# Low halves of the input projection's weights: one VectorE operation per slot in place of four on GpSimd

## The diff under test

In slots 0 to 10 GpSimd no longer makes the low half; only in the last slot (s = 11) it still makes the one of the slot after, and waits until VectorE's are done. VectorE makes the low half of slot s+1's weights in slot s (s = 1 to 11) in one operation of 128x2048, after `gla_step(l, 4s)`, the copy of the token group and `row_at(l, 4s)`, and before `gla_step(l, 4s + 1)`.

```diff
@@ gpsimd, in_proj
                     w = l * PROJ + s + 2
                     for q in range(4 * s, 4 * s + 3):
                         gla_step(l, q)
-                    if 4 * s + 3 == LEVELS_AT + 1:
-                        gla_step(l, 4 * s + 3)
-                    low(w + 1, w % 2, raw_of(w))
-                    if 4 * s + 3 != LEVELS_AT + 1:
-                        gla_step(l, 4 * s + 3)
+                    if s == IN_SLOTS - 1:
+                        gp.wait_ge(sem("lo_ready"), w)
+                        low(w + 1, w % 2, raw_of(w))
+                    gla_step(l, 4 * s + 3)
@@ vector, in_proj
                             if (s, m) not in FEAT_OF:
                                 tokens(l, s, m)
                         row_at(l, q)
+                        if m == 0 and s > 0:
+                            w = l * PROJ + s + 1
+                            dve.wait_ge(sem("hi_ready"), w + 1)
+                            dve.wait_ge(sem("lo_ready"), w)
+                            v.tensor_tensor(w_lo[w % 2][:], raw_of(w)[:], w_hi[w % 2][:].bitcast(F32),
+                                            ALU.subtract).then_inc(sem("lo_ready"), 1)
                         gla_step(l, q + 1)
                         row_at(l, q + 1)
```

## The computation

```python
h = rms_norm(x, p['g_norm1']) * (1.0 + sc1) + sh1
hc = rms_norm(xc, p['g_norm1']) * (1.0 + sc1c) + sh1c
z = jnp.split(h @ p['w_in'], offs, axis=-1)
zc = jnp.split(hc @ p['w_in'], offs, axis=-1)
o_a, oc_a = mixer_global_gqa(z[0:3], zc[0:3], p, cos, sin, ctx_out)
o_b, oc_b = mixer_window_gqa(z[3:6], zc[3:6], p, cos, sin, ctx_out)
o_c, oc_c = mixer_gla(z[6:11], zc[6:11], p)
o_d, oc_d = mixer_mlstm(z[11:17], zc[11:17], p)
```

## The kernel as it stood

| | |
|---|---|
| time, median of 3 runs | 1745.42 us (1744.97 to 1747.95) |
| profiled execution | 1744.71 us, span 1742.9 us |
| TensorE matmul busy | 1670.3 us, 96% |
| VectorE busy | 1154.1 us, 66% |
| ScalarE busy | 866.4 us, 50% |
| GpSimd busy | 276.8 us, 16% |
| GpSimd `w_lo` (L895) | 124 operations, 177.3 us, mean 1459 ns |
| VectorE busy, 1060 to 1100 us | 37.89 of 40 us |
| TensorE busy, 1100 to 1180 us | 76.82 of 80 us |

### One profiled run, no edit

How to read it: one execution, slowest core, us unless ns; L and a number is a source line. 1 busy time by engine, 2 the same in 40 slices (tenths; PEclk the granted TensorE clock), 3 DMA queues, 4 the chain that set the end, 5 groups by cost and what they waited for, 6 DMA issues and landing times.

```text
span 1742.9 us, 29052 instructions
## 1 busy us (share of the span) xinstructions
PE 1670.3 (96%) x11814; PEld 1483.0 (85%) x11814; DVE 1154.1 (66%) x1536; ACT 866.4 (50%) x1402; POOL 276.8 (16%) x216
## 2 busy tenths in 40 slices
PE   6999999989999999999999989999999999999998
PEld 4789898768879999999999969879777788989896
DVE  5475646667449886986986967754766594747462
ACT  5433325656228555546545663323665382717261
POOL 0333641402200000000000033452312300000000
PEclk9999999999999999999999999999999999999999
DMA  9541112200356457267276033232300374727151
GB/s 389 161 170 47 53 49 106 98 2 2 145 169 239 172 205 314 74 256 286 72 301 241 24 114 125 75 108 85 134 1 2 123 277 156 272 90 293 70 194 49
DMA packets 45457, 250.28 MB, mean 144 GB/s; under 512 B 5998, under 2 KB 7452, under 8 KB 26652
## 3 DMA queue, kind: packets, MB, share of 16 engines
q1 hardware_dynamic: 43420, 245.49, 38.0%
q10 hardware_dynamic: 1920, 3.15, 0.5%
HBM read 218.73 MB, written 26.74 MB: 141 GB/s over the span
## 4 chain that ended last, share of the span: by engine, by line
PE 56%; DVE 9%; ACT 5%; issue 3%; DMA 1%; POOL 1%; ACTq 0%; DVEq 0%; SPq 0%
PE ps L3654 20%; PE ps L3617 10%; PE ps L3573 7%; PE ps L3125 6%; PE ps L3325 3%; PE ps L3532 1%; PE ps L3378 1%; PE ps L3034 1%; ACT op_hi L1629 1%; DMA raw<-w_modl 1%; DVE w_lo L2729 1%; POOL w_lo L895 1%; ACT h_mlp L1111 1%; ACT w_hi L1605 1%; ACT x_add L1645 1%
## 5 line engine op out<-in xcount | busy, mean ns | idle before, releaser
L895 POOL TENSOR_TENSOR w_lo<-raw,w_hi 128x512 fp32r<-128x512 f32 x124 | 177.3, 1459 | 903.6 <-ACT w_hi L1049 881.9
L3654 PE MATMUL ps<-op_hi,w_hi 128*128 128x384 f32 x880 | 298.4, 339 | 5.9 <-ACT x_add L1645 2.5
L3654 PE MATMUL ps<-op_hi,w_lo 128*128 128x384 f32 x880 | 295.6, 336 | 0.0
L3654 PE MATMUL ps<-op_lo,w_hi 128*128 128x384 f32 x880 | 295.6, 336 | 0.0
L3654 PEld LDWEIGHTS ps<-op_hi,w_hi 128*128 128x128 f32 x880 | 165.2, 188 | 13.5 <-issue 7.5
L3654 PEld LDWEIGHTS ps<-op_lo,w_hi 128*128 128x128 f32 x880 | 165.3, 188 | 0.0
L3654 PEld LDWEIGHTS ps<-op_hi,w_lo 128*128 128x128 f32 x880 | 165.2, 188 | 0.0
L1605 ACT ACTIVATE w_hi<-raw 128x1024 fp32r<-128x1024 f32 x96 | 101.9, 1065 | 124.7 <-PE ps L3654 63.8
L1519 ACT ACTIVATE w_hi<-raw 128x1024 fp32r<-128x1024 f32 x80 | 82.7, 1053 | 141.1 <-PE ps L3617 120.6
L3325 PE MATMUL ps<-w_hi,h_hi 128*128 128x256 f32 x448 | 131.4, 293 | 0.0
L2729 DVE TENSOR_TENSOR w_lo<-raw,w_hi 128x1024 fp32r<-128x1024 f32 x96 | 116.2, 1218 | 22.2 <-ACT w_hi L1605 22.1
(11 more groups left out here) (414 smaller groups left out, 3961.5 us busy)
## 6 DMA issues: line engine op xcount, KB each, us to landing
raw<-w_big SPq DMA_DIRECT2D x96, 1024.0 KB, 6.0
raw_m<-w_modl SPq DMA_DIRECT2D x21, 1024.0 KB, 6.6
op_hi<-op_cache SPq DMA_DIRECT2D x21, 768.0 KB, 4.7
op_lo<-op_cache SPq DMA_DIRECT2D x21, 768.0 KB, 6.7
raw<-w_modl SPq DMA_DIRECT2D x14, 1024.0 KB, 5.1
op_hi<-op_cache SPq DMA_DIRECT2D x21, 512.0 KB, 3.8
op_lo<-op_cache SPq DMA_DIRECT2D x21, 512.0 KB, 5.1
first_mod<-w_modl SPq DMA_DIRECT2D x8, 1024.0 KB, 20.8
```

The lines of the kernel that those rows point to most:

```text
L895: ins = nc.gpsimd.tensor_tensor(w_lo[r][:, ks, :], src[:, ks, :], w_hi[r][:, ks, :].bitcast(F32), ALU.subtract)
L3654: ins = mm(bank(base + g, 0, h), wide(w)[:, k, g * P:(g + 1) * P], ops[hl][:, k, 0:h], start=(p in FRESH and k == 0 and q == 0), stop=(k = ...
```

## Expected

The prediction took TensorE to bound the kernel, almost without idle time in the input projections. Layer 1's losses of 12 to 13 us and layer 0's 0 to 1 us gave 1745.4 + 13 = 1758 us, range 1749 to 1767 us.

## Measured

Change in run time: +0.94%.

The change makes the kernel slower: 1761.72 us (1757.94 to 1767.72, four runs) against 1745.53 us (1744.97 to 1747.95, four runs), a ratio of 1.0094 with a 95% interval of 1.0078 to 1.0109. The profiled execution took 1757.94 us, with a span of 1756.1 us. It is the fastest of the four; the slowest has the lowest granted clock of them (0.985 against 0.990).

The account below looks back on a forecast made before the run.

Parts of the forecast that it names:

- the mechanism in layer 1: Layer 1, slots 4 to 9: the row load, issued only behind VectorE's low half, lands late and VectorE stands still before merges.
- VectorE gets time back from GpSimd: Gates, slots 2 to 4: without GpSimd's low halves VectorE gets 8 us back per layer against 7 us added.
- Slot 2's low half is late for TensorE by some 2 us in layer 1: Layer 1: slot 2's low half comes after the gates, just after TensorE wants it; 2 us, entered at slot 3.
- The row wait: Layer 1: late rows delay merges TensorE waits for; 1 us in slot 5, 4 in 6, 3 in 7, 1 in 8.
- The preparation of attention: Layer 1, after the input slots: attention is prepared later, costing 1 to 2 us.
- Layer 0 at 0 to 1 us: All of layer 0: it has no rows of modulation weights to wait for, so it loses only 0 to 1 us.
- The way to the other side: Row waits fall into VectorE's idle time, layer 1's 3 to 4 us TensorE idle vanish: 1742 us; faster by over 0.2%: 0.06.

## Review

### Why the prediction was right, and where it was not

The prediction said slower, 1758 us, within 1749 to 1767; 1761.7 was measured, against 1745.5 before. The direction and the mechanism in layer 1 held. Two terms of the sum were wrongly sized, one too large and one too small. That the total came within 4 us is partly luck.

**Main cause.** VectorE now makes the low half just ahead of work that others wait for, and this is paid in two main places. The first is the order of the loads. In layer 1 SyncE issues a row of modulation weights behind the load of the next weights, which waits for the low half. VectorE needs that row right after the low half that it now makes itself, so it stood idle in each of slots 4 to 9: 31.7 us of waits for rows in place of 10.1 us, and TensorE waited behind it for merges. With the row loads moved ahead of the weight loads the changed kernel took 1750.1 us, and the kernel before with the same move 1741.0 us in place of 1745.4; so some 7.1 of the 16.2 us are this. The second is the low half made in each of slots 10 and 11, whose 2.3 us on VectorE stand ahead of the first attention results: 6.0 us. The remaining 3 us lie in slots 1, 2 and 9 and are not clear of noise in the times. More than half of the 9.1 us that are not rows lies in layer 0, which loads none: 5.3 us of lag from the end of slot 8 to the end of attention when the traces are laid beside each other.

**VectorE gets time back from GpSimd: right.** The forecast was 8 us back per layer against 7 us added in slots 2 to 4, because GpSimd's operations slow VectorE's beside them. In layer 1 it was 7.7 us back against 6.8 us added there, and six scans fell from 6.16 to 2.00 us. Over the whole kernel VectorE's busy time rose by 16 us though 50.2 us were added. With low halves on VectorE in slots 3 to 8 alone and the rows out of the way the kernel took 1740.8 us, the same within about 3 us as with none of them (1741.0).

**Slot 2's low half is late for TensorE by some 2 us in layer 1: right.** TensorE waited 1.5 us for `w_lo` there, and the lag behind the kernel before rose by 1.6 us from slot 0 to the middle of slot 4.

**The row wait: the mechanism right, its size too large.** Forecast were 9 us in slots 5 to 8 of layer 1; the runs give 7.1 for all rows, and the traces laid beside each other 6.6 between the middle of slot 4 and slot 9 (a lag of +4.1 growing to +10.8). In slot 7 the forecast put the landing of the row 5.8 us behind the low half's end; measured from the load's issue it is the same, 1160.05 to 1165.89. What was missed is that the kernel before already paid for late rows, 4.4 us, so that not every microsecond of the new waits was an added one.

**The preparation of attention: the step that failed.** The sum had 1 to 2 us for it in layer 1 and, with layer 0 put at 0 to 1 us in all, practically nothing in layer 0. It costs 6.0 us: moving only the low halves of slots 10 and 11 to VectorE took the kernel before from 1745.75 to 1751.73 us, and taking only these back took the changed kernel with rows first from 1750.1 to 1744.1 us. Layer 1 was sized about rightly: the first exponentials, which TensorE waits for, come 1.2 us later there. The error is in layer 0, where the sum looked only at rows, of which there are none. VectorE's chain there (token copy, rotary preparation, maxima) ends in the same exponentials. The 2.28 us put into it moved the first maxima from 301.05 to 303.03 and the exponentials by 2.2 us of added lag, and TensorE's wait for them grew from 1.07 to 3.26 us (in layer 1 from 3.12 to 4.27). Then the granted clock was 0.50 from 306 to 308 us where the kernel before had 1.00, and the lag grew by another 1.4 us. The half clock behind this wait is in all three traces with these two slots on VectorE and in none of the five others. It is not certain that all of the 1.4 us is added, as three of those five have a stretch of half clock later in the same attention. About 1 us of the 6.0 has no row of its own.

**Layer 0 at 0 to 1 us: wrong.** Its lag grew by 1.7 us in slot 9, where the low half stands behind the token copy and ahead of the last merge (TensorE waits 1.4 us for it), and by 3.6 us from there to the end of attention. Up to the end of slot 8 the low halves of layer 0 cost nothing: the lag is -1.9 us at 101 us and still at 228.6 us.

**The way to the other side** was that the row waits hide in VectorE's idle time while the freed time removes TensorE's idle, and the kernel ends at 1742 us. What happens when the row is not behind the low half comes near it: with VectorE's low halves in slots 3 to 8 alone and rows first the kernel stands at 1740.8 us. But the kernel before gets to 1741.0 us with the load order alone, so that no gain from VectorE's low halves shows even then.

### What to carry to other kernels

When an operation moves to another engine, look for what is queued behind its semaphore: a load issued behind it, and needed by the same engine right after it, turns 2 us of work into a wait of a whole transfer. The place in the engine's order costs more than the duration: of these operations of 2.3 us each, 12 (those of slots 3 to 8) cost nothing that shows and 4 (those just ahead of attention) cost 6 us. An engine that is full because it is in front (TensorE at 100% before attention) doesn't mean that the engine preparing its next phase has slack; ask what that phase's first instruction waits for, and ask it for every layer.

### What the runs showed of the hardware

- A short wait can be paid twice, and not in every run. In the changed kernel with slots 10 and 11 back on GpSimd, TensorE waited 3.26 us for a merge of layer 1, and its granted clock was 0.66 from 1150 to 1160 us, a mixture of the two levels, 2.4 and 1.2 GHz. In the profiled run of the changed kernel the same wait of 3.24 us left 1.00. The changed kernel's four runs spread over 9.8 us; with rows first, nine of ten runs lay within 2.5 us. That the clock makes this spread was not isolated.

```profile
1151.16 0.81 PE L3244 MATMUL ps<-eqk 32*128 32x128 f32 x8 [3.26 <-DVE sacc L2188]
1151.90 1.01 PE L3135 MATMUL ps<-h_hi,w_hi 128*128 128x512 f32 x2
```

  Two matmuls behind this wait take 1.01 us; two of the same line and shape took 0.61 us behind the 3.24 us wait of the changed kernel.
- With 120 us of GpSimd's low halves gone, VectorE's other operations took 34.2 us less (50.2 us added, busy time up by 16.0 us).
- One VectorE operation of 128x2048 took 2.28 us, less than two of 128x1024 (2 x 1.22 us).
